# Memory pairs computed with both token parts in one pass of 512 columns, and their heads' row sums inverted one product sooner

### What does this kernel compute?

```python
h = rms_norm(x, g_pre)
qa, ka, va, ga, qb, kb, vb, gb, fb, qm, gm = split(h @ w_in)
out_a = moba_attention(qa, ka, va, rel_bias)            # 6 heads, causal, block-sparse
out_b = forgetting_attention(qb, kb, vb, log_f(fb))     # 6 heads, causal, forget gate
km, vm = split(rms_norm(mem, g_mem) @ w_mem_kv)         # 256 memory tokens
out_m = softmax(qm @ km.T * 128**-0.5) @ vm             # 4 "memory" heads
y = concat(out_a * silu(ga), out_b * silu(gb), out_m * silu(gm))
x = x + rms_norm(y @ w_out, g_post)
```

### What was edited?

`packed(p)` is gone: all pairs take the packed way, so the four memory pairs now have the 512-column matmuls, the wider copies, `low_half` and `merge`, and the first product may begin once the high part is there (`hi_done`). `merge_count` and `five_added` count from pair 0. Second, VectorE's two `invert` of a memory head move from product C to product B.

```diff
         def merge_count(p, i):
-            return 3 * (p - NM) + [TOK_D, TOK_F, TOK_G].index(i) + 1
+            return 3 * p + [TOK_D, TOK_F, TOK_G].index(i) + 1
...
-                if packed(p):
-                    pe.wait_ge(hi_done, operand(p, i) + 1)
-                    for k in range(KH):
-                        pe.matmul(bank[:], w[:, 0, k], both[:, k], start=i in (TOK_A, TOK_B) and k == 0, stop=False,
-                                  skip_group_check=True)
+                hi = both[:, :, 0]
+                pe.wait_ge(hi_done, operand(p, i) + 1)
+                for k in range(KH):
+                    pe.matmul(bank[:], w[:, 0, k], both[:, k], start=i in (TOK_A, TOK_B) and k == 0, stop=False,
+                              skip_group_check=True)
                 pe.wait_ge(lo_done, operand(p, i) + 1)
                 for k in range(KH):
-                    if packed(p):
-                        last = pe.matmul(bank[:, T2:S], w[:, 1, k], hi[:, k], start=False, stop=k == KH - 1,
-                                         skip_group_check=True)
-                    else:
-                        last = three(bank[:, 0:T2], (w[:, 0, k], w[:, 1, k]), (hi[:, k], lo[:, k]),
-                                     i in (TOK_A, TOK_B) and k == 0, k == KH - 1)
+                    last = pe.matmul(bank[:, T2:S], w[:, 1, k], hi[:, k], start=False, stop=k == KH - 1,
+                                     skip_group_check=True)
...
                 if i == TOK_C:
-                    if p > NM:
+                    if p > 0:
                         act.wait_ge(merged, merge_count(p - 1, TOK_G))
-                    elif p > 0:
-                        act.wait_ge(e_less_six, p)
-                    act.activation(one_six[:, parts], halves(d_ps[p % 2])[:, parts], ACTF.Copy).then_inc(six_taken, 1)
+                    act.activation(one_six[:], halves(d_ps[p % 2]), ACTF.Copy).then_inc(six_taken, 1)
...
-                if packed(p):
-                    act.wait_ge(merged, merge_count(p, i))
-                else:
-                    act.wait_ge(used, operand(p, i) + 1)
+                act.wait_ge(merged, merge_count(p, i))
...
-                    last = dve.tensor_tensor(five[:, parts], halves(d_ps[p % 2])[:, parts], five[:, parts], ALU.add)
-                    if packed(p):
-                        last.then_inc(five_added, 1)
-                        dve.wait_ge(five_added, p - NM + 1)
-                        last = dve.tensor_tensor(five[:, 0], five[:, 0], five[:, 1], ALU.add)
-                    last.then_inc(last_two_ready, 1)
+                    dve.tensor_tensor(five[:], halves(d_ps[p % 2]), five[:], ALU.add).then_inc(five_added, 1)
+                    dve.wait_ge(five_added, p + 1)
+                    dve.tensor_tensor(five[:, 0], five[:, 0], five[:, 1], ALU.add).then_inc(last_two_ready, 1)
...
-                if i in (TOK_D, TOK_F, TOK_G) and packed(p):
+                if i in (TOK_D, TOK_F, TOK_G):
                     merge(p, i)
...
-                    if i == 2:
+                    if i == 1:
                         invert(head, 0)
                         invert(head, 1)
```

More of the change, by code:

```diff
@@ L281, in halves @@
             return bank[:].rearrange("p (h t) -> p h t", h=2)
-        def packed(p):
-            return p >= NM
         def merge_count(p, i):
-            return 3 * (p - NM) + [TOK_D, TOK_F, TOK_G].index(i) + 1
+            return 3 * p + [TOK_D, TOK_F, TOK_G].index(i) + 1
         def pb(name):
@@ L698, in product @@
                 w = weights(operand(p, i))
-                hi, lo = token_operand(i)
                 both = both_parts(i)
-                if packed(p):
-                    pe.wait_ge(hi_done, operand(p, i) + 1)
-                    for k in range(KH):
-                        pe.matmul(bank[:], w[:, 0, k], both[:, k], start=i in (TOK_A, TOK_B) and k == 0, stop=False,
-                                  skip_group_check=True)
+                hi = both[:, :, 0]
[3 more added lines that the diff above has]
+                              skip_group_check=True)
                 pe.wait_ge(lo_done, operand(p, i) + 1)
                 for k in range(KH):
-                    if packed(p):
-                        last = pe.matmul(bank[:, T2:S], w[:, 1, k], hi[:, k], start=False, stop=k == KH - 1,
-                                         skip_group_check=True)
-                    else:
-                        last = three(bank[:, 0:T2], (w[:, 0, k], w[:, 1, k]), (hi[:, k], lo[:, k]),
-                                     i in (TOK_A, TOK_B) and k == 0, k == KH - 1)
+                    last = pe.matmul(bank[:, T2:S], w[:, 1, k], hi[:, k], start=False, stop=k == KH - 1,
+                                     skip_group_check=True)
                 last.then_inc(used, 1)
@@ L1111, in take_product @@
                     act.wait_ge(used, operand(p, i) + 1)
-                cols = slice(0, S if packed(p) else T2)
-                parts = slice(0, 2 if packed(p) else 1)
                 if i == TOK_A:
@@ L1116, in take_product @@
                         first_taken(act, p - 1, 0)
-                    act.activation(c_ps[:, cols], d_ps[p % 2][:, cols], ACTF.Copy, scale=-1.0).then_inc(c_seeded, 1)
+                    act.activation(c_ps[:], d_ps[p % 2][:], ACTF.Copy, scale=-1.0).then_inc(c_seeded, 1)
                 if i == TOK_B:
@@ L1120, in take_product @@
                         late_half_taken(p - 1)
-                    act.activation(five[:, parts], halves(e_ps)[:, parts], ACTF.Copy, scale=-1.0).then_inc(five_taken, 1)
+                    act.activation(five[:], halves(e_ps), ACTF.Copy, scale=-1.0).then_inc(five_taken, 1)
                 if i == TOK_C:
-                    if p > NM:
+                    if p > 0:
                         act.wait_ge(merged, merge_count(p - 1, TOK_G))
-                    elif p > 0:
-                        act.wait_ge(e_less_six, p)
-                    act.activation(one_six[:, parts], halves(d_ps[p % 2])[:, parts], ACTF.Copy).then_inc(six_taken, 1)
+                    act.activation(one_six[:], halves(d_ps[p % 2]), ACTF.Copy).then_inc(six_taken, 1)
             def late_half_taken(p):
@@ L1168, in second_strip @@
                 else:
-                    if packed(p):
-                        act.wait_ge(merged, merge_count(p, TOK_G))
-                    else:
-                        act.wait_ge(used, operand(p, i) + 1)
+                    act.wait_ge(merged, merge_count(p, TOK_G))
                     src = d_ps[p % 2][:, 0:T2]
@@ L1581, in take_product @@
                     dve.wait_ge(five_taken, p + 1)
-                    dve.tensor_tensor(halves(e_ps)[:, parts], halves(e_ps)[:, parts], one_six[:, parts], ALU.subtract
+                    dve.tensor_tensor(halves(e_ps), halves(e_ps), one_six[:], ALU.subtract
                                       ).then_inc(e_less_six, 1)
@@ L1598, in merge @@
                 dst = high
-                if i != TOK_G and (p - NM) % 2:
+                if i != TOK_G and p >= NM and (p - NM) % 2:
                     half = int(i == TOK_F)
```

### What did one profiled run look like?

How to read it: one execution, slowest core, us unless ns; L and a number is a source line. 1 busy time by engine, 2 the same in 40 slices (tenths; PEclk the granted TensorE clock), 3 DMA queues, 4 the chain that set the end, 5 groups by cost and what they waited for, 6 DMA issues and landing times.

```text
span 897.5 us, 13815 instructions
## 1 busy us (share of the span) xinstructions
PE 866.9 (97%) x5181; PEld 764.9 (85%) x5181; DVE 733.1 (82%) x1070; ACT 537.2 (60%) x932; POOL 75.5 (8%) x84
## 2 busy tenths in 40 slices
PE   8988999999999999999999999999999999999995
PEld 6888998987888888888888888888888877778884
DVE  5889978888888888888888989888888885975558
ACT  5894665555656565656565656565656585665452
POOL 0000220000000000000030303030301000000000
PEclk9999999999999999999999999999999999999998
DMA  9961567467668667667567667667654497566854
GB/s 303 283 173 47 164 167 158 114 174 167 162 147 205 153 168 185 153 175 178 153 175 177 153 170 182 153 176 176 153 130 106 138 363 268 161 214 193 286 200 187
DMA packets 179143, 161.37 MB, mean 180 GB/s; under 512 B 7353, under 2 KB 144217, under 8 KB 177670
## 3 DMA queue, kind: packets, MB, share of 16 engines
q1 hardware_dynamic: 169942, 141.62, 51.7%
q0 software_dynamic: 8704, 16.78, 13.5%
q10 hardware_dynamic: 432, 2.10, 0.7%
HBM read 152.33 MB, written 43.28 MB: 218 GB/s over the span
## 4 chain that ended last, share of the span: by engine, by line
PE 72%; DVE 15%; ACT 7%; issue 4%; DMA 1%; POOL 1%; DVEq 0%; SPq 0%; ACTq 0%; POOLq 0%
PE d_ps L704 19%; PE d_ps L709 10%; PE e_ps L704 9%; PE e_ps L709 5%; PE c_ps L704 5%; DVE ring L1463 4%; PE pt_ps L814 3%; PE c_ps L709 2%; DVE sums L1490 2%; ACT ring L1021 2%; PE score_ps L654 1%; PE score_ps L653 1%; PE score_ps L655 1%; PE d_ps L653 1%; PE d_ps L655 1%
## 5 line engine op out<-in xcount | busy, mean ns | idle before, releaser
L1463 DVE TENSOR_TENSOR ring<-raw,ring 128x1024 fp32r<-128x1024 f32 x134 | 164.7, 1231 | 53.6 <-ACT ring L1021 53.5
L1463 DVE TENSOR_TENSOR ring<-sums,ring 128x1024 fp32r<-128x1024 f32 x112 | 137.5, 1228 | 50.3 <-ACT ring L1021 50.1
L1021 ACT ACTIVATE ring<-raw 128x1024 fp32r<-128x1024 f32 x134 | 140.6, 1057 | 40.9 <-PE d_ps L655 13.5
L704 PE MATMUL d_ps<-late,ring 128*128 128x512 f32 x576 | 145.2, 394 | 1.3 <-DVE five L1590 1.3
L1021 ACT ACTIVATE ring<-sums 128x1024 fp32r<-128x1024 f32 x112 | 118.1, 1054 | 20.0 <-DVE sums L1490 18.4
L704 PEld LDWEIGHTS d_ps<-late,ring 128*128 128x128 f32 x576 | 103.4, 189 | 20.0 <-DVE five L1590 1.5
L709 PEld LDWEIGHTS d_ps<-late,ring 128*128 128x128 f32 x576 | 78.6, 190 | 5.6
L709 PE MATMUL d_ps<-late,ring 128*128 128x256 f32 x576 | 80.2, 282 | 0.0
L1490 DVE TENSOR_TENSOR sums<-raw 128x1024 f32<-128x1024 f32 x56 | 68.8, 1229 | 0.0
L1490 DVE TENSOR_TENSOR sums<-sums,raw 128x1024 f32<-128x1024 f32 x56 | 68.5, 1224 | 0.0
L653 PE MATMUL d_ps<-late,ring 128*128 128x256 f32 x224 | 64.9, 290 | 2.4 <-DVE ring L1463 1.1
(11 more groups left out here) (392 smaller groups left out, 1901.7 us busy)
## 6 DMA issues: line engine op xcount, KB each, us to landing
raw<-in_w_in_dram SPq DMA_DIRECT2D x112, 512.0 KB, 5.8
sum_dram<-in_w_out_dram POOLq DMA_DIRECT2D x32, 512.0 KB, 7.3
raw<-sum_dram SPq DMA_DIRECT2D x32, 512.0 KB, 3.8
raw<-in_w_out_dram SPq DMA_DIRECT2D x24, 512.0 KB, 7.3
raw<-in_w_mem_kv_dram SPq DMA_DIRECT2D x16, 512.0 KB, 8.4
sum_dram<-in_w_out_dram SPq DMA_DIRECT2D x16, 512.0 KB, 6.6
sum_dram<-sum_dram SPq DMA_DIRECT2D x16, 512.0 KB, 6.5
stage<-in_x_dram SPq DMA_DIRECT2D x4, 1024.0 KB, 9.6
```

Of the source, the lines that this page charges most:

```text
L704: pe.matmul(bank[:], w[:, 0, k], both[:, k], start=i in (TOK_A, TOK_B) and k == 0, stop=False, skip_group_check=True)
L1021: act.activation(dst, src, ACTF.Copy).then_inc(hi_done, 1)
L1463: return dve.tensor_tensor(dst, a_, hi_.bitcast(F32), ALU.subtract)
```

### How long did it take before?

| | |
|---|---|
| median of 3 runs | 899.11 us (898.73 to 899.76) |
| the profiled execution's own time | 899.35 us |
| its span | 897.5 us |
| TensorE busy with matmuls, of the span | 866.9 us, 97% |
| VectorE busy | 733.1 us, 82% |
| ScalarE busy | 537.2 us, 60% |
| mean granted clock | 0.995 |

### What did the forecast say?

VectorE, with its waits on ScalarE, was taken to bound pairs 1 to 4, TensorE the pairs behind. Pair 0 +2.7, pair 1 +1.5, pairs 2 and 3 +2.4, pair 4 -2.0: +4.6 us, 903.7 us, range 899.0 to 906.0.

### Faster or slower?

About level: a run takes 0.36% more time than it did.

Six runs of each on the same chip: 903.0 us median after (901.84 to 903.48), 899.8 before (898.73 to 900.08); ratio 1.0036, 95% interval 1.0023 to 1.0049. The forecast was +4.6 us and 903.7. The profiled execution after has a span of 901.1 us.

What follows compares the result with a forecast made beforehand.

Steps and rivals of the forecast that it cites:

- What bounds pairs 1 to 4: Start of pair 1 to end of pair 4: VectorE, with its waits on ScalarE, sets the end.
- The chain has no product in it: Pairs 1 to 4: no TensorE product among the chain's first entries, used against TensorE's pace deciding.
- TensorE's saving of 0.08 us a product: Four memory pairs: packed products take 2.80 us, not 2.88; 2.2 us over 28 products, counted as 0.
- Pair 1: Pair 1: -0.2 us to G's low part, plus `five`, merges and B's wait; +1.5 us.
- Pairs 2 and 3: Pairs 2 and 3: -0.5 us for the stretch to G's low part, 1.7 for the rest; +1.2 us each.
- Pair 4: Pair 4, already packed: gains by earlier reciprocals alone, 1.4 us at the merge and 0.67 at F's high part; -2.0 us.
- Pair 0: Pair 0: work added on VectorE ahead of the forget gate's first step delays what follows; +2.7 us.
- pair 0's gate near 116.3: End of pair 0: VectorE's gate, at 113.59 before, would come near 116.3.
- The first rival: Pair 0 absorbs its delay by VectorE's idle time or shorter GpSimd steps: +1.9 us, 901.0 us; chance 0.28.
- The sum: Whole kernel: 2.7 + 1.5 + 2.4 - 2.0 = +4.6 us.
- The signs to look for: Trace signs listed beforehand, such as 1.4 us wait at G's low part, later gate and `five`, pair 4 near 24 us.
- That the earlier reciprocals give nothing: Pairs 1 to 4: exponentials not done by then, so old waits stay; +11.1 us, 910.2 us; chance 0.06.
- That TensorE's pace decides: Memory pairs: products start on the high part alone and save 2.2 us, giving 896.9 us; chance 0.16.

Runs made afterwards that it cites:

- the third experiment: Kernel before with reciprocals moved to product B and pairs 1 to 3 packed, pair 0 not: 901.38 us, ratio 1.0018 to the kernel before.
- the first: Kernel before with only the reciprocals moved from product C to product B, memory pairs not packed: 893.8 us, ratio 0.9930.
- the second experiment: Changed kernel with the reciprocals put back to product C, all pairs packed: 909.85 us, ratio 1.0109 to the kernel before.

### Why was the prediction right, and where its sizes were off?

- **What bounds pairs 1 to 4.** VectorE's chain, as read from the earlier trace rows. Shown in both directions: 6.2 us faster with less waiting and no change in the products, 6.9 us slower with the reciprocals late. VectorE has 16 instructions more, four a pair. For pair 1, whose window the prediction did not look at, the reading was too wide: TensorE was busy throughout there, and taking VectorE's wait away did not shorten the pair. The two engines were about level in it: work added to VectorE made it longer, time taken from VectorE did not make it shorter. "The chain has no product in it" was also too strong: none is named among the first in the earlier trace rows, but two products of pair 4, of 1.83 and 1.84 us, are among the chain's five longest pieces. TensorE's saving of 0.08 us a product was taken as 0; no experiment takes it out alone, but TensorE's idle time in pair 2 grew from 2.4 to 3.4 us, as forecast, and it is busier by 0.6 us only, part of that at a lower clock (last section).
- **Pair 1.** Forecast +1.5 us, measured +1.6 (3.6 - 2.0). Its main pieces are seen: 3.0 us for the stretch was 3.03, the 0.3 at B was 0.27, and `five` takes 129.64 - 128.92 = 0.72.
- **Pairs 2 and 3.** Forecast +1.2 each, measured +1.1 and +0.9.
- **Pair 4.** Forecast -2.0, measured -1.9 (5.5 to 3.6). The wait of 0.67 us for F's high part was to go whole; 0.20 of it stayed.
- **Pair 0.** This term missed: forecast +2.7, measured +2.0 at pair 1's first sum, and 1.6 by the medians of the third experiment. The step that failed is "pair 0's gate near 116.3". The first step of the forget gate was 2.9 us later, near what was said, and I carried that through GpSimd unchanged, with 112.62 - 105.91 = 6.7 us from that step to ScalarE's exponential. It was 114.22 - 108.83 = 5.4: GpSimd's first two instructions took 3.16 and 1.27 us, not 3.97 and 1.79. So the exponential, and the gate 0.97 us behind it, were 1.6 us later and not 2.7; the gate's first instruction then took 0.75 us from start to start instead of 0.34, which makes the 2.0. The link from the exponential to the gate held, and the merges of F and G cost nothing in it, as said. The first rival named the cause, GpSimd's steps being shorter at another moment, and it gave back 1.3 us, but it did not absorb the delay.
- **The sum.** Forecast 4.6; measured 3.6 in the profiled executions' starts and 3.2 in the medians. Of the 1.0 us between forecast and starts 0.7 is pair 0, 0.5 is pairs 2 and 3, and pairs 1 and 4 go 0.2 the other way. The 0.4 between starts and medians is not explained.
- **The signs to look for.** Two of them missed. `five` was said to start 3 to 6 us later in pairs 1 to 3 and started 1.8, 2.9 and 3.7 later (128.92 in pair 1 against 127.08), since pair 0's part was smaller. Pair 4 was said to last near 24 us and lasted 24.94 from product A to product A; from mark to mark on VectorE it was 24.3.
- **The rivals.** That pair 0 absorbs its delay is ruled out by the third experiment's profile. That the earlier reciprocals give nothing is ruled out by the first. That TensorE's pace decides is ruled out for the packed kernel, by the second experiment and by the chain. It is right for pair 1 of the kernel before, and for another kernel: with the waits gone and nothing packed, TensorE fills pairs 3 and 4 entirely. There the rule of the Trainium skill that larger matmuls are more efficient (Perfetto Trace Analysis, Matmuls), true by 0.08 us a product here, could begin to pay; but joining the halves costs more than that, as the 5.5 us between 898.05 and 892.58 show.

### What carries over to other kernels?

A wider matmul that leaves its result in two halves moves work to the engines that join them; before trading, look which engine's chain sets the time of just those stages, each of them, and not at the shares of the whole kernel. Two edits made together can hide each other: here one was worth -6.2 us alone, the other +9.8, and the pair +3.2. When an instruction waits for another engine, look at what is queued behind it: moving the query copies behind the operands that they held up gave 5.0 us. A chain that runs through an engine beside busy ones need not keep its length when it is shifted: GpSimd's part was 1.3 us shorter here.

### What did the runs show that was not expected?

GpSimd and VectorE seem to slow each other. GpSimd's first forget-gate instruction, the same in each, took 3.97 us before, 3.16 after, 4.30 with the query copies moved and 5.44 when started 2.0 us sooner; a low part of VectorE that takes 1.2 us elsewhere took 2.10 beside them, and GpSimd's third, 1.49 us before (L2011), became 2.46.

TensorE's granted clock fell once inside pair 2 after the change (0.94 over the pair), which it did not before (1.00). The product G of pair 2 on TensorE, and the windows ahead of and in it (the column before the last two is the granted clock):

```profile
158.21 3.12 PE L699 MATMUL d_ps<-late,ring 128*128 128x512 f32 x8 [1.92 <-DVE five L1568]
161.12 1.70 PE L703 MATMUL d_ps<-late,ring 128*128 128x256 f32 x8
```

```profile
152.00:158.20 6.20, 4.28 (x30) 3.73 (x28) 4.64 (x9) 4.46 (x9) 0.74 (x1) 1.00 0.63 100
...
160.00:162.70 2.70, 2.70 (x13) 2.41 (x12) 2.70 (x6) 0.12 (x1) 0.00 (x0) 0.55 0.56 136
```

After TensorE had waited 1.92 us for `five` (and been busy for 4.28 of 6.2 us), the granted clock had a mean of 0.55 over 160.0 to 162.7, most of it at the 1.2 GHz level, and the product took 4.45 us from its first start to the next instruction's (162.66 - 158.21) where 2.8 is usual. It cost nothing that VectorE's marks show: pair 2 added 1.1 us to the delay of VectorE's marks, and pair 3, with no such stretch, 0.9.
